# Sample pairs and out-projection of a decoder layer: eight modulation chunks of the weight stream move from the U tiles to the first two output groups

### What does this kernel compute?

```python
m = silu(c) @ w_ada + b_ada                 # 9 conditioning rows -> shift, scale, gate, twice
h = rms_norm(x, g_pre) * (1 + scale1) + shift1
q, k, v, u = split(h @ w_in)                # 2048 -> 4096
attn = diff_attend(q, k, v)                 # 8 heads; samples also read a paged cache
pooled = pool_mix(u)                        # windows 2, 4, 8, 16, then w_pool
m = concat(rms_norm(attn), pooled) @ w_out  # 2048 -> 2048
x = x + gate1 * rms_norm(m, g_post)
h = rms_norm(x, g_pre_ffn) * (1 + scale2) + shift2
x = x + gate2 * rms_norm(square(relu(h @ w1)) @ w2, g_post_ffn)
```

### What does the change do?

The two U groups hold product chunks alone. The first two of the four output groups become dense, with two modulation chunks a tile: tiles 0 to 3 carry the second half of `scale2` (8 chunks, which the U tiles carried before), tiles 4 to 7 the first half of `shift2`, tiles 8 to 15 its second half, one a tile. The stream is as long as before, 272 chunks. The block `scale2` is made on VectorE in output tile 3 (`OUT_SCALE`), no longer ahead of the output projection; ScalarE waits for it there, scales up to two of the finished tiles `m` a step until it has caught up (tiles 3 to 5), and scales `x` in tiles 5 to 12, where it was 1 to 8.

```diff
-STREAM = 8 + 12 * QUARTERS + 12 * Q_GROUPS + 8 * (U_GROUPS + OUT_GROUPS) + 36 * GROUPS
+OUT_DENSE, OUT_PART = 2, 8
+OUT_SCALE = (KT - OUT_PART) // 2 - 1
+STREAM = 8 + 12 * (QUARTERS + Q_GROUPS) + 4 * U_GROUPS + 8 * OUT_GROUPS + 4 * OUT_DENSE + 36 * GROUPS
...
     def fill_ada(f):
 
+        if f >= 8:
+            return [], None
...
     def x_parts(n):
 
-        return (2 * n - 2, 2 * n - 1) if 1 <= n <= KT // 2 else ()
+        first = 2 * (n - OUT_SCALE - 2)
+        return (first, first + 1) if 0 <= first < KT else ()
+
+    def m_parts(n):
+
+        def until(n):
+            return max(0, min(n + 1, 2 * (n - OUT_SCALE + 1)))
+        return range(until(n - 1), until(n)) if n < KT - 1 else ()
...
# ScalarE
-        act.wait_ge(gate_done, 6)
+        act.wait_ge(gate_done, 5)
...
-                if n < KT - 1:
-                    scale_m(n)
+                if n == OUT_SCALE:
+                    act.wait_ge(gate_done, 6)
+                for m in m_parts(n):
+                    scale_m(m)
...
# VectorE
-            if f == 15:
-                mod_part(0, fill(f)[1], fill(f)[2] - 1)
...
-        dve.wait_ge(part_done, 1)
-        dve.scalar_tensor_tensor(scale2[:, :, :], mod_of(SCALE2), 1.0,
-                                 gain[:, G_PRE_FFN:G_PRE_FFN + KT].unsqueeze(2).to_broadcast([P, KT, NSEQ]),
-                                 ALU.add, ALU.mult).then_inc(gate_done, 1)
-        dve.wait_ge(gate_done, 6)
+        dve.wait_ge(gate_done, 5)
+
+        def make_scale2():
+
+            mod_part(0, out_use(OUT_SCALE // 4), DENSE[OUT_SCALE % 4] - 1)
+            dve.wait_ge(part_done, 1)
+            dve.scalar_tensor_tensor(scale2[:, :, :], mod_of(SCALE2), 1.0,
+                                     gain[:, G_PRE_FFN:G_PRE_FFN + KT].unsqueeze(2).to_broadcast([P, KT, NSEQ]),
+                                     ALU.add, ALU.mult).then_inc(gate_done, 1)
...
         for t in range(OUT_GROUPS):
             for j in range(4):
+                if 4 * t + j == OUT_SCALE:
+                    make_scale2()
...
# TensorE
-        for t in range(OUT_GROUPS - 1):
+        for n in range(4 * OUT_DENSE):
+            c4, use, off, j = out_chunk(n)
+            for i in range(2):
+                k = OUT_PART + 2 * n + i
+                ada_part_chunk(k // KT, use, off - 2 + i, k % KT, k == KT)
+            for h in range(2):
+                product_half(c4, use, off, j, h, m_hi, m_lo, mix_wait)
+        for t in range(OUT_DENSE, OUT_GROUPS - 1):
             super4(OUT_C4 + t, out_use(t), 1, 4 * t, m_hi, m_lo, mix_wait)
...
# the order of the stream
     for n in range(U_GROUPS):
-        chunks += place([chunk(w_in, first_u + U_ORDER[4 * n + j]) for j in range(4)], SUPER, (14 + n,))
+        chunks += place([chunk(w_in, first_u + U_ORDER[4 * n + j]) for j in range(4)], PLAIN, ())
```

More of the change, by code:

```diff
@@ L273, in out_use @@
     def out_use(n):
-        return 2 + 3 * (QUARTERS + Q_GROUPS) + 2 * (U_GROUPS + n)
+        return 2 + 3 * (QUARTERS + Q_GROUPS) + U_GROUPS + 2 * n + min(n, OUT_DENSE)
     def ffn_use(g):
@@ L279, in ffn_use, with out_chunk @@
         return out_use(OUT_GROUPS) + 1 + 9 * g
+    def out_chunk(n):
+        return OUT_C4 + n // 4, out_use(n // 4), (DENSE if n // 4 < OUT_DENSE else SUPER)[n % 4], n % 4
     def fill(f):
@@ L285, in fill @@
             return Q_C4 + f // 4, 2 + 3 * (QUARTERS + f // 4), DENSE[f % 4], f % 4
-        n = f // 4 - 2
-        return U_C4 + n, 2 + 3 * (QUARTERS + Q_GROUPS) + 2 * n, SUPER[f % 4], f % 4
+        if f < 16:
+            return U_C4 + f // 4 - 2, 2 + 3 * (QUARTERS + Q_GROUPS) + f // 4 - 2, PLAIN[f % 4], f % 4
+        return out_chunk(0)
     def fill_ada(f):
+        if f >= 8:
+            return [], None
         c4, use, off, j = fill(f)
[L292 to L296, removed]
+        nb = 10 + 2 * (f // 4) + j // 2
+        return [(nb, off - 2, 2 * (j % 2)), (nb, off - 1, 2 * (j % 2) + 1)], nb if j % 2 else None
     def seq_view(ap):
@@ L321, in x_parts @@
     def x_parts(n):
-        return (2 * n - 2, 2 * n - 1) if 1 <= n <= KT // 2 else ()
+        first = 2 * (n - OUT_SCALE - 2)
[4 more added lines that the diff above has]
+        return range(until(n - 1), until(n)) if n < KT - 1 else ()
     def out_next(t, j):
-        if j < 3:
-            return OUT_C4 + t, out_use(t), SUPER[j + 1], j + 1
-        return (OUT_C4 + t + 1, out_use(t + 1), SUPER[0], 0) if t + 1 < OUT_GROUPS else first_chunk(0)
+        n = 4 * t + j + 1
+        return out_chunk(n) if n < KT else first_chunk(0)
     block = nc.Block()
@@ L2008, in weight_stream @@
     for n in range(U_GROUPS):
-        chunks += place([chunk(w_in, first_u + U_ORDER[4 * n + j]) for j in range(4)], SUPER, (14 + n,))
+        chunks += place([chunk(w_in, first_u + U_ORDER[4 * n + j]) for j in range(4)], PLAIN, ())
     w_mix = np.concatenate([w_out[D // 2:], w_out[:D // 2]])
     for n in range(OUT_GROUPS):
-        chunks += place([chunk(w_mix, 4 * n + j) for j in range(4)], SUPER, (16 + n,))
+        chunks += place([chunk(w_mix, 4 * n + j) for j in range(4)], *((DENSE, (14 + 2 * n, 15 + 2 * n)) if n < OUT_DENSE else (SUPER, (16 + n,))))
     for g in range(GROUPS):
```

### Where does the old version spend its time?

The page is one execution under the profiler, slowest core; times in us unless marked ns, Lnnn a source line. Parts: engine busy times, 40 slices in busy tenths (PEclk is TensorE's granted clock), DMA queues, the critical chain, the costliest instruction groups (busy, mean ns, idle before and its releaser), DMA issues.

```text
span 1493.0 us, 26969 instructions
## 1 busy us (share of the span) xinstructions
PE 1446.6 (97%) x10274; PEld 1313.3 (88%) x10274; DVE 799.7 (54%) x1258; ACT 517.5 (35%) x733; POOL 102.9 (7%) x177
## 2 busy tenths in 40 slices
PE   5999999999899998999999999999999999999996
PEld 1777777778588877999998999999999999999996
DVE  2655558856756568665334444333554344445554
ACT  2222233434456445333322333332333232333331
POOL 1000000067410000000000000000000000000002
PEclk9999999999999999999999999999999999999998
DMA  9999988889687777444445544445544444444431
GB/s 366 345 326 323 325 305 318 284 308 360 226 321 257 258 256 248 141 152 158 143 160 200 176 160 148 147 162 185 192 158 144 157 151 141 143 155 152 141 113 71
DMA packets 87880, 316.40 MB, mean 212 GB/s; under 512 B 12176, under 2 KB 12432, under 8 KB 87168
## 3 DMA queue, kind: packets, MB, share of 16 engines
q1 hardware_dynamic: 79200, 287.87, 56.1%
q0 software_dynamic: 5216, 22.51, 4.1%
q10 hardware_dynamic: 3392, 5.01, 0.9%
HBM read 309.56 MB, written 5.80 MB: 211 GB/s over the span
## 4 chain that ended last, share of the span: by engine, by line
PE 83%; DMA 6%; DVE 3%; POOL 2%; issue 2%; ACT 2%; POOLq 1%; SPq 0%; DVEq 0%; ACTq 0%
PE bank L1538 69%; PE bank L1609 7%; DMA raw<-in_stream 4%; PE bank L1500 3%; PE bank L1515 2%; DMA k_pages<-in_kc 1%; DMA pools_out<-u 1%; DMA pool_w<-in_w_pool 1%; ACT w_hi L390 1%; DVE w_lo L782 1%; PE bank L1861 1%; POOLq L1377 0%; POOL win L1396 0%; POOL win L1398 0%; ACT pair L639 0%
## 5 line engine op out<-in xcount | busy, mean ns | idle before, releaser
L390 ACT ACTIVATE w_hi<-raw 128x1024 fp32r<-128x1024 f32 x352 | 361.8, 1054 | 352.8 <-PE bank L1538 232.8
L782 DVE TENSOR_TENSOR w_lo<-raw,w_hi 128x1024 fp32r<-128x1024 f32 x352 | 419.6, 1225 | 117.1 <-ACT w_hi L390 114.9
L1538 PE MATMUL bank<-m_hi,w_hi 128*128 128x320 f32 x1280 | 397.4, 310 | 1.0 <-issue 0.6
L1538 PE MATMUL bank<-m_hi,w_lo 128*128 128x320 f32 x1280 | 395.5, 309 | 0.0
L1538 PE MATMUL bank<-m_lo,w_hi 128*128 128x320 f32 x1280 | 395.5, 309 | 0.0
L1538 PE MATMUL bank<-h_hi,w_hi 128*128 128x320 f32 x1216 | 379.2, 312 | 0.0
L1538 PE MATMUL bank<-h_hi,w_lo 128*128 128x320 f32 x1216 | 375.7, 309 | 0.0
L1538 PE MATMUL bank<-h_lo,w_hi 128*128 128x320 f32 x1216 | 375.7, 309 | 0.0
L1538 PEld LDWEIGHTS bank<-m_hi,w_hi 128*128 128x128 f32 x1280 | 240.3, 188 | 15.0 <-issue 15.0
L1538 PEld LDWEIGHTS bank<-h_hi,w_hi 128*128 128x128 f32 x1216 | 228.2, 188 | 23.2 <-issue 23.2
L1538 PEld LDWEIGHTS bank<-m_lo,w_hi 128*128 128x128 f32 x1280 | 240.3, 188 | 0.0
(11 more groups left out here) (237 smaller groups left out, 1095.3 us busy)
## 6 DMA issues: line engine op xcount, KB each, us to landing
raw<-in_stream SPq DMA_DIRECT2D x544, 512.0 KB, 5.0
k_pages<-in_kc POOLq DMA_DIRECT2D x16, 512.0 KB, 9.3
v_pages<-in_vc POOLq DMA_DIRECT2D x16, 512.0 KB, 6.9
x<-in_x_cm ACTq DMA_DIRECT2D x1, 2560.0 KB, 12.2
x<-in_x_cm POOLq DMA_DIRECT2D x1, 2560.0 KB, 10.8
v_out<-v_cm POOLq DMA_DIRECT2D x1, 1280.0 KB, 9.5
k_out<-back POOLq DMA_DIRECT2D x1, 1280.0 KB, 10.2
y_out<-x SPq DMA_DIRECT2D x2, 640.0 KB, 3.0
```

Of the source, the lines that this page charges most:

```text
L390: act.activation(w_hi[2 * (j % 2) + h][:, :], raw[slot][:, h * 1024:(h + 1) * 1024], ACT.Copy).then_inc(hi_ready, 1)
L782: dve.tensor_tensor(w_lo[q][:, :], raw[slot][:, h * 1024:(h + 1) * 1024], w_hi[q][:, :], ALU.subtract).then_inc(slot_used[slot], 1)
L1538: last = pe.matmul(bank[j % 2][:, 0:T], w[q][:, k * P:(k + 1) * P], v[:, 8 * h + k, :], start=(h == 0 and k == 0 and n == 0), stop=(h == 1 ...
```

### How fast was the old version?

| | us |
|---|---|
| median of 3 runs | 1502.26 (1497.86 to 1507.72) |
| the profiled execution | 1494.64 |
| its span | 1493.0 |
| PE busy | 1446.6 (97%) |
| VectorE (DVE) busy | 799.7 (54%) |
| ScalarE (ACT) busy | 517.5 (35%) |
| GpSimd (POOL) busy | 102.9 (7%) |
| bytes moved by DMA | 316.40 MB, mean 212 GB/s |

### What was expected?

TensorE was taken to bound the kernel before and after the move. 1502.3 - 2.5 (load waits saved) + 0.5 (VectorE and ScalarE chains) + 0.5 (reload of x) gave about 1500.8 us; predicted 1500.5 us, range 1494 to 1507.

### Did it help?

Change in run time: +0.66%.

| | before | after |
|---|---|---|
| median, us (20 runs each) | 1497.39 (1489.32 to 1507.72) | 1508.05 (1502.22 to 1517.62) |
| ratio | | 1.0066, 95% interval 1.0051 to 1.0081 |
| span of the profiled execution, us | 1493.0 | 1506.5 |

The change makes the kernel slower, by 0.66% or 9.9 us. The predicted time was 1500.5 us, with 1494 to 1507 as the range.

A forecast was written before the change was run, and what follows sets the result against it.

The forecast's parts named there:

- By TensorE's work alone the sum is zero: Pairs' stage and output tiles: eight chunks of 0.98 us move about 7.8 us from one stage into the other.
- 2.5 us of the 2.9 us of load waits in the pairs' stage are saved: Pairs' stage, 380 to 400 us: TensorE's waits on pooling weights (1.6 us) and K pages (1.3 us) shrink by 2.5 us.
- A dense output tile asks for 342 GB/s, under 414, and x adds 0.5 us of waits: Output stage: 3.15 MB in 9.20 us fits the queues; reloading x, 2.6 MB, adds 0.5 us in the first tiles.
- The dense Q tiles, taken as proof: Q tiles: a dense stretch ran at 333 GB/s with TensorE busy 19.09 of 20 us, cited for dense output tiles.
- -2.5 + 0.5 + 0.5: Load waits saved in the pairs' stage, 0.5 us lost there on VectorE and ScalarE chains, 0.5 us from reloading x.
- the term of 0.5: First output tiles: new waits from the reload of x, 2.6 MB, put at 0.5 us.
- The way to the slower side: Dense output tiles wait for stream or VectorE, 1 us each over eight: about 1508 us; slower by over 1%: 0.03.
- The other suspect: Output tile 3: dense tiles wait for VectorE making scale2, the alternative cause for 1 us a tile; no separate chance.

### Why was the prediction wrong?

**The main cause.** The output projection's first dense tiles starve for weights. In the profile after, the first eight tiles take 83.15 us from 405.71 to 488.86 us; eight tiles of 7.24 us of products and 1.83 us for two modulation chunks are 72.6 us. The missing 10.6 us are 6.7 us ahead of tile 1's products, 1.5 us for the clock that fell in this delay (8.74 us for its products in place of 7.24), and 0.97, 0.70 and 0.64 us ahead of tiles 3, 5 and 7. Three things meet there. The four-buffer ring stands still from about 387 to 407 us, since the buffer to be refilled next holds a modulation chunk that no one uses before output tile 0. When it opens, the 2.6 MB of x go out at the same moment, and x goes first: from 407 to 415 us it moves 2.36 MB, the stream 0.31 MB. And the four chunks that lie in the ring last for only 1.33 tiles of three chunks, where they lasted for two tiles of two chunks. The first two alone open no gap: the kernel before also reloads x as the ring opens, and with the eight chunks left out altogether the stream's queue even stood still for 35.4 us in one piece; neither shows a gap in its first output tiles. As an estimate from the sizes: up to the products of tile 3, about 27 us on, the stream owes 8 chunks (12 less the 4 held), 8.4 MB; with x that is 11 MB, or 407 GB/s of the 415 that the queues reach.

With the ring opened earlier (the first two modulation chunks taken ahead of the pooling products) the kernel took 1500.35 us, 6.0 us less than with the change as it is, and the delay ahead of tile 1 was gone. With the dense tiles begun four tiles later it took 1499.94 us, 7.5 us less. The part of x is shown by traces more than by times. With x reloaded in two pieces the delay ahead of tile 1 fell to 2.3 us, but one of 4.7 us opened ahead of tile 3, where the second piece went, and the time stayed (8.4 us over before). With x all but left out the gap ahead of tile 1 was 0.9 us, in an execution 6 us faster than the median of its run, and the cost of the change fell from 9.9 to 5.4 us against a control with the same cut, a fall that is hardly clear of its interval.

**The sum that fits the measured time.** Without the eight chunks the kernel before took 7.5 us less (0.9950); put into the output tiles as second chunks of a pair they cost 1.83 - 0.98 = 0.85 us each, 6.8 us; the gaps are 10.6 us. -7.5 + 6.8 + 10.6 = +9.9 us, as measured. The first term has an interval of about 2.7 us to either side, and the gaps are those of one execution, so the agreement to a tenth is luck. The same sum for the other kernels, with the time of the eight dense tiles in the profile beyond 9.07 us each as the gaps, in us:

| the change, and | gaps | sum | measured over before |
|---|---|---|---|
| nothing else | 10.6 | +9.9 | +9.9 |
| first two modulation chunks taken early | 2.6 | +1.9 | +3.9 |
| x in two pieces | 10.1 | +9.4 | +8.4 |
| dense tiles four tiles later | 3.6 | +2.9 | +2.4 |
| x all but left out, against its control | 3.9 | +3.2 | +5.4 |

It misses by up to 2.2 us, which is inside the intervals. The two profiled executions of the kernels before and after differ by 13.5 us: there the output projection starts 3.6 us earlier only, and -3.6 + 6.8 + 10.6 = +13.8 us.

**"By TensorE's work alone the sum is zero": right.** Forecast were 7.8 us out of the U tiles' stage and 7.8 into the output tiles; shown are 7.5 out (uncertain by 2.7) and 6.8 in.

**"2.5 us of the 2.9 us of load waits in the pairs' stage are saved": not shown.** The 1.6 us for the pooling weights did go, but waits for K pages grew to 1.7 us and one of 2.4 us for V pages came, with a fall of the clock behind it. How much the pages cost on average in the changed kernel stays open; with the eight chunks left out of the kernel before, nothing beyond their own 7.5 us came back.

**"A dense output tile asks for 342 GB/s, under 414, and x adds 0.5 us of waits": this step failed.** The term measured 10.6 us. The step compared the mean rate of a dense output tile with the most that the queues carry. What counts is what lies in the ring when the stage begins, and what else is issued then: four held chunks are 1.33 dense tiles, where they were two tiles before, and x was to come on top of the 342 GB/s. The dense Q tiles, taken as proof, are another case. They enter from a running ring and load no x. They ask for less: eight of them run from 198.7 to 291.4 us in the trace of the kernel before (the start is not about 235 us), 11.6 us each with the attention work between their products, so 3.15 MB a tile are about 271 GB/s on average. They also take one of the two modulation chunks between the halves of a product, which releases a buffer mid-tile. That last difference was not tried alone.

**The time it started from.** The sum began at 1502.3 us, the median of 3 runs; over 20 runs the kernel before takes 1497.39 us. As a change the sum was -1.5 us (-2.5 + 0.5 + 0.5) and +9.9 us were measured, 11.4 us apart. The 10.6 us for the term of 0.5 are most of it, and the 2.5 us that did not come back are the next.

**The way to the slower side was the one that happened.** "Dense output tiles wait for the stream at 1 us a tile, about 1508 us" named the wait, and got no chance of its own. That 1508 is also the measured time is partly luck: the figure starts 4.9 us too high and takes 2.5 us off for load waits. The cost came in one delay of 6.7 us with its clock and three small gaps, not as 1 us a tile. The other suspect, VectorE making `scale2` in tile 3, is not what holds: with the first two modulation chunks taken early this work took 0.71 + 0.31 + 0.31 us, and in the gap of 1.81 us behind it the split of the next product chunk began at 445.34 us, after ScalarE had waited 4.2 us for the stream.

### What carries over to other kernels?

Where a ring of buffers is refilled in fixed order, look at which chunk the next refill waits for when the consumer is about to pause, and when that chunk is used: a chunk read straight from the ring by the engine that pauses locks all loads behind it. Moving chunks from the end of one stage to the start of the next changes what the ring holds at the border, so count there the bytes owed against the time up to each use, with every other load of those microseconds, and not the mean rate of the stage. Look at who gets the bytes in a window of a few us, as a mean over a longer one hides which load goes first. The four-tile delay of the dense groups kept the same work and removed 7.5 of 9.9 us, and still gained nothing over the kernel before (2.4 us slower, interval from 0.1 us faster to 4.8 us slower).

### What did the hardware show that was not expected?

- A wait of TensorE cost more than its length. After the 2.4 us wait for V pages the granted clock was 0.50 (the lower of the two levels, 1.2 GHz) from 390 to 395 us, and the first group of pooling products took 2.43 us where it took 1.34 in the kernel before. In the delay ahead of tile 1, behind a wait of 2.4 us for the stream, it fell again and was 0.50 from 420 to 425 us, which cost 1.5 us in the products of that tile. With the first two modulation chunks taken ahead of the pooling products, right behind a wait of 2.9 us for V pages, these two took 3.41 us, not 1.83. The Trainium skill, "TensorE: Matmul & The Clock Gate", section "What's actually happening", says that the clock is either full or half. The 0.50 in these 5 us windows agrees.
- The bulk load of x went ahead of the stream of weights that was issued 0.6 us behind it: 2.36 MB beside 0.31 MB in 8 us, 59 packets beside 64 in the second half of them.
- A second modulation chunk behind the first takes 0.85 us, not 0.98: two in a row show as 1.83 us in every dense tile.
- Splitting the load of x moved the delay from tile 1 (6.7 to 2.3 us) to tile 3 (4.7 us), for a change of the time inside the intervals.
